# Modulation products of two bodies in one block of 128 records, with a second buffer for the odd half

### What does this kernel compute?

```python
def adaln_params(c, w_ada, b_ada):
    m = jax.nn.silu(c) @ w_ada + b_ada           # (9, 2048) @ (2048, 9 * 2048)
    return jnp.split(m[:, None, :], 3 * N_SUBLAYERS, axis=-1)

sh1, sc1, gt1, sh2, sc2, gt2, sh3, sc3, gt3 = adaln_params(c, w_ada, b_ada)
x = x + MACARON * gt1 * swiglu(modulate(x, g_ffn1, sh1, sc1), w1_ffn1, w3_ffn1, w2_ffn1)
heads, state = mixer(modulate(x, g_mix, sh2, sc2))
x = x + gt2 * (heads @ w_out)
x = x + MACARON * gt3 * swiglu(modulate(x, g_ffn2, sh3, sc3), w1_ffn2, w3_ffn2, w2_ffn2)
```

### What does the change do?

TensorE does both halves of a group at the start of the even body, one after the other; the odd body has none. The even half stays in `adaw`; the odd half gets a buffer of its own, `ada2`, on the memory of `hf` and `sq`, with a semaphore of its own. Those tiles, and `rev` in them, are in use until the opening stage is over, so the first odd load waits for `h_ready` and for the store of `rev`. The place of the loads in SyncE's program is as before, and what they wait for of `ada_used` is shifted by one half.

```diff
+        ada2 = at("ada2", [P, 2, KT * P], F32, mix0 + 6 * HEADS * T * 4)
+        assert 2 * KT * P * 4 <= 2 * 2 * SQL * T * 4
...
             def ada_pair(seg, i, odd, group):
 
-                if isinstance(i, int) and seg.pair0 + i == 0:
+                if isinstance(i, int) and seg.pair0 + i < 2:
                     sp.wait_ge(S["ada_used"], 2 * STEPS0)
+                    if odd:
+                        sp.wait_ge(S["h_ready"], STEPS0)
+                        sp.wait_ge(S["rev_stored"], 16)
                 else:
-                    sp.wait_ge(S["ada_used"], 2 * STEPS0 + seg.pair0 + i)
+                    sp.wait_ge(S["ada_used"], 2 * STEPS0 + seg.pair0 - 1 + i)
                 for j in range(2):
-                    sp.dma_start(adaw[:, j, :], w_ada[bass.ds(2 * KT + 2 * seg.pair0 + GROUP * group + 2 * j + odd, 1), :, :]
-                                 .rearrange("a p n -> p (a n)")).then_inc(S["ada_landed"], 16)
+                    sp.dma_start((ada2 if odd else adaw)[:, j, :], w_ada[bass.ds(2 * KT + 2 * seg.pair0 + GROUP * group + 2 * j + odd, 1), :, :]
+                                 .rearrange("a p n -> p (a n)")).then_inc(S[f"ada_landed{odd}"], 16)
...
-            def ada_body(seg, i, odd, group):
-                if not odd:
-                    pe.wait_ge(S["ada_turned"], group)
-                pe.wait_ge(S["ada_landed"], 32 * (seg.pair0 + 1) + 32 * i)
-                ada_slots(adaw[:, :, :], odd)
+            def ada_group_of(group):
+
+                pe.wait_ge(S["ada_turned"], group)
+                for odd in range(2):
+                    pe.wait_ge(S[f"ada_landed{odd}"], 32 * (group - 2 * KT // GROUP + 1))
+                    ada_slots((ada2 if odd else adaw)[:, :, :], odd)
 
             def pair(seg, i, mid_b=None, ada=None):
-                if seg.ada:
-                    ada_body(seg, i, *ada)
+                if ada is not None:
+                    ada_group_of(ada)
...
                 for i in range(2):
-                    pair(seg, i, None, (i, g))
+                    pair(seg, i, None, None if i else g)
                 with pe.Fori(1, seg.bodies // 2) as i:
-                    pair(seg, 2 * i, None, (0, i + g))
-                    pair(seg, 2 * i + 1, None, (1, i + g))
+                    pair(seg, 2 * i, None, i + g)
+                    pair(seg, 2 * i + 1)
```

More of the change, by code:

```diff
@@ L363, in decoder_layer @@
         ss2 = pairs[2]
-        names = """ld_small ld_x w_landed0 w_landed1 hi_ready lo_ready w_used acc_a_read acc_b_read ada_landed
+        names = """ld_small ld_x w_landed0 w_landed1 hi_ready lo_ready w_used acc_a_read acc_b_read ada_landed0 ada_landed1
             adax_landed0 adax_landed1 adax_landed2 ada_used ada_turned ada_fin first_done
```

### Where does the old version spend its time?

How to read it: one execution, slowest core, us unless ns; L and a number is a source line. 1 busy time by engine, 2 the same in 40 slices (tenths; PEclk the granted TensorE clock), 3 DMA queues, 4 the chain that set the end, 5 groups by cost and what they waited for, 6 DMA issues and landing times.

```text
span 2536.1 us, 56636 instructions
## 1 busy us (share of the span) xinstructions
PE 2440.4 (96%) x23023; PEld 2326.4 (92%) x23023; DVE 1166.4 (46%) x1811; ACT 898.1 (35%) x1098; POOL 45.2 (2%) x87
## 2 busy tenths in 40 slices
PE   5899999999999999799999998989999999999999
PEld 4799999999999999799888765979999999999999
DVE  2343444444444445675344434564445444454444
ACT  2332322332223234564244323453333333333332
POOL 0032000000000000000000000000000000000000
PEclk8999999999999999899999999989999999999999
DMA  8988777777787765558889998533444444444444
GB/s 320 401 323 299 291 288 292 288 279 277 296 309 279 280 228 165 196 184 309 324 317 345 358 371 328 187 133 136 166 162 167 164 166 166 160 170 166 165 165 153
DMA packets 140004, 619.48 MB, mean 244 GB/s; under 512 B 17896, under 2 KB 24320, under 8 KB 90736
## 3 DMA queue, kind: packets, MB, share of 16 engines
q1 hardware_dynamic: 135792, 608.54, 65.3%
q0 software_dynamic: 4096, 9.27, 1.0%
HBM read 608.29 MB, written 11.03 MB: 244 GB/s over the span
## 4 chain that ended last, share of the span: by engine, by line
PE 89%; DMA 6%; DVE 2%; SPq 2%; ACT 1%; issue 1%; ACTq 0%
PE banks L707 26%; PE banks L708 25%; PE banks L709 25%; PE banks L628 5%; DMA adax<-in_w_ada_dram 2%; PE banks L862 1%; PE banks L866 1%; DMA raw<-in_w_in_dram 1%; SPq L535 1%; DMA kv_b<-in_wink_dram 1%; PE banks L804 1%; DMA adaw<-in_w_ada_dram 1%; PE banks L800 0%; PE banks L675 0%; PE banks L974 0%
## 5 line engine op out<-in xcount | busy, mean ns | idle before, releaser
L707 PE MATMUL banks<-h_hi,w_hi 128*128 128x288 f32 x3696 | 1099.5, 297 | 27.6 <-DVE h_lo L1332 21.4
L708 PE MATMUL banks<-h_lo,w_hi 128*128 128x288 f32 x3696 | 1093.5, 296 | 0.0
L709 PE MATMUL banks<-h_hi,w_lo 128*128 128x288 f32 x3696 | 1092.7, 296 | 0.0
L1300 DVE TENSOR_TENSOR w_lo<-raw,w_hi 128x1024 fp32r<-128x1024 f32 (+2 forms) x670 | 764.3, 1182 | 607.0 <-ACT w_hi L1037 600.5
L1037 ACT ACTIVATE w_hi<-raw 128x1024 fp32r<-128x1024 f32 (+2 forms) x670 | 673.2, 1026 | 938.1 <-PE banks L709 564.8
L707 PEld LDWEIGHTS banks<-h_hi,w_hi 128*128 128x128 f32 x3696 | 698.2, 189 | 52.0 <-issue 48.5
L708 PEld LDWEIGHTS banks<-h_lo,w_hi 128*128 128x128 f32 x3696 | 698.1, 189 | 0.7
L709 PEld LDWEIGHTS banks<-h_hi,w_lo 128*128 128x128 f32 x3696 | 697.7, 189 | 0.0
L707 PE MATMUL banks<-g_hi,w_hi 128*128 128x288 f32 x1376 | 408.6, 297 | 0.0
L708 PE MATMUL banks<-g_lo,w_hi 128*128 128x288 f32 x1376 | 406.7, 296 | 0.0
L709 PE MATMUL banks<-g_hi,w_lo 128*128 128x288 f32 x1376 | 406.6, 295 | 0.0
(11 more groups left out here) (223 smaller groups left out, 1095.3 us busy)
## 6 DMA issues: line engine op xcount, KB each, us to landing
raw<-in_w_dram SPq DMA_DIRECT2D x166, 1024.0 KB, 4.8
adaw<-in_w_ada_dram SPq DMA_DIRECT2D x112, 1024.0 KB, 6.7
raw<-in_w_dram SPq DMA_DIRECT2D x64, 896.0 KB, 4.5
raw<-in_w_in_dram SPq DMA_DIRECT2D x49, 1024.0 KB, 7.7
adax<-in_w_ada_dram SPq DMA_DIRECT2D x32, 1024.0 KB, 12.8
raw<-in_w_dram SPq DMA_DIRECT2D x32, 960.0 KB, 4.8
raw<-in_w_out_dram SPq DMA_DIRECT2D x16, 1024.0 KB, 4.8
kv_a<-in_vpool_dram SPq DMA_DIRECT2D x36, 256.0 KB, 4.7
```

Source lines behind the costliest of these rows:

```text
L707: pe.matmul(bank[:, 0:T], hi, m_hi[:, k, :], start=k == 0, stop=False)
L708: pe.matmul(bank[:, 0:T], hi, m_lo[:, k, :], start=False, stop=False)
L709: last = pe.matmul(bank[:, 0:T], lo, m_hi[:, k, :], start=False, stop=k == nk - 1)
L1300: dve.tensor_tensor(w_lo[:, r, a:b], raw[:, r, a:b], w_hi[:, r, a:b].bitcast(F32), ALU.subtract).then_inc(S["lo_ready"], 1)
```

### What were the times without the change?

| | |
|---|---|
| median of 3 runs | 2542.79 us (2542.13 to 2543.57) |
| profiled execution: its own time | 2538.05 us |
| profiled execution: span | 2536.1 us |
| mean granted TensorE clock | 0.986 |
| PE busy | 2440.4 us, 96% |
| DVE busy / ACT busy | 1166.4 us, 46% / 898.1 us, 35% |
| L628, modulation records on `adaw` | x3584, busy 109.4 us |
| DMA | mean 244 GB/s over the span |

### What was expected?

The prediction took TensorE as the bound where the change acts and summed 2543 + 105 (first wait) + 167 (27 later waits) - 9 (saved switches) = 2806 us, with 2740 to 2850 us in 8 of 10 cases.

### Did it help?

Slower: a run takes 12.5% more time than it did.

| | before | after |
|---|---|---|
| median of 4 runs each, us | 2543.18 (2542.13 to 2543.90) | 2861.09 (2859.42 to 2865.34) |
| ratio | | 1.1249, 95% interval 1.1235 to 1.1263 |
| profiled span, us | 2536.1 | 2863.7 |
| mean granted TensorE clock | 0.986 | 0.935 |
| TensorE (PE) waiting for DMA into `adaw` or `ada2` | 1.2 us | 263.3 us, 28 times |

The change costs 318 us. Where it prints `ada<-in_w_ada_dram`, the tile is `ada2`.

What follows compares the result with a forecast made beforehand.

Steps and rivals of the forecast that it cites:

- The first odd load stands behind the store of `rev`: Opening stage: odd half issued at about 230 us, landing near 238, wanted at 132.1; about 105 us, once.
- The other 27 odd halves are queued behind the second body's weights: Each later group: odd half lands 10.4 us after the weights' issue; TensorE stands about 6.2 us each, 167 us in all.
- Fewer switches between the two kinds of product: Steady body: one long block takes 4.10 us against 4.42 for two; 0.32 us less in 28 groups, 9 us.
- The clock shouldn't add much: after a wait of 12.36 us the matmuls run at 0.14 us at once: TensorE behind the new waits: matmuls at full speed at once, so no clock term in the sum.

### Why was the prediction right on the waits and wrong on the time?

The kernel slowed by 318 us, from 2543.2 to 2861.1 us (ratio 1.1249, interval 1.1235 to 1.1263), because each odd half of the modulation weights is loaded too late for the joined block. TensorE waits for it 263.3 us in all, and its clock falls in those waits, which costs about 66 us more (47 in the records behind the waits, an estimated 19 in the products after them). Forecast were 2806 us and a range up to 2850: the direction and the two waits held, the term for the clock did not, the sum was 55 us short, and the time lies outside the range. The waits themselves came out 10 us shorter than forecast (262 us against 272), which hid a part of the missing 66.

- **The first odd load stands behind the store of `rev`**, a table that lay in the new buffer's memory and that GpSimd stores only after 64 small loads; forecast about 105 us, once. Held: TensorE waited 102.0 us, and with `rev` moved, so that the store needn't be waited for, that wait was 11.1 us and the kernel took 2773.4 us, 88 us less.
- **The other 27 odd halves are queued behind the second body's weights**, about 2 us before the block; forecast 6.2 us each, 167 us. Held: 6.0 us each, 161 us. Two small things in the working are to be set right: the block begins 407.19 - 404.81 = 2.4 us after the weights' issue, where the sum used 2.3, and the 2.8 us for each further MB had no row beside it. At the 429 GB/s of such a wait in the changed kernel a MB takes 2.4 us, and 4.8 + 2 x 2.4 = 9.6 us from the issue is what was measured within 0.2 us (9.8). With the order of the loads changed on top of the moved `rev`, so that each odd half is issued about a body earlier, the kernel took 2541.6 us against 2773.4, and no group but the first waited. Both had the second buffer; it was the place in the queue that mattered.
- **Fewer switches between the two kinds of product** save 0.32 us a group, forecast 9 us. Held in the steady groups: with the early loads, two bodies take 29.22 us with one block of 128 records and 29.56 with two blocks of 64, 0.34 us less. The whole kernels took 2541.6 and 2550.3 us, but those 8.7 us hold other things too, and are no clean measure of the switches. With long blocks and early loads the kernel is not measurably faster than before (ratio 0.9989, interval 0.9976 to 1.0002): the first group still waits 5.6 us, and with the slow work behind that wait it takes back about 8 us of the 9.5.
- **"The clock shouldn't add much: after a wait of 12.36 us the matmuls run at 0.14 us at once"**: this step failed. The term was set to nothing and is about 66 us. In a steady group the granted clock behind the wait is 0.50 (1.2 GHz), the 64 records of the odd half take 3.64 us instead of 1.95, and the next products 0.24 instead of 0.133 us; over all 28 groups a record of the odd half takes 419 ns in the mean instead of 273. With spare products run inside the wait the clock stayed at 1.00, the records took 1.95 us, and the kernel took 2809.7 us, 51 us less, with more work done.

The failed step was a misreading. The row `106.12 12.36 DMA adax<-in_w_ada_dram` is from the chain of waits: it says that the transfer took 12.36 us on the chain that ended last, not that TensorE stood still so long. These rows of the kernel before (stretches: length, busy us of PE, PEld, DVE, ACT and POOL, clock, DMA share, GB/s) show what TensorE did:

```profile
106.20:114.90 8.70, 8.70 (x164) 8.14 (x164) 1.81 (x6) 1.55 (x3) 0.00 (x0) 1.00 1.03 400
114.90:118.40 3.50, 0.07 (x4) 0.00 (x0) 1.91 (x3) 1.69 (x4) 0.00 (x0) 1.00 1.03 388
118.40:120.50 2.10, 1.97 (x65) 1.78 (x65) 0.00 (x0) 0.00 (x0) 0.00 (x0) 1.00 1.06 399
```

It was busy until 114.9 us and idle for 3.5 us, so the row bears on a wait of 3.5 us and not on one of 12.36 us, and none of the forecast waits was that short. The same trace had a better precedent in its own timeline of TensorE, in the opening stage (start us, length us, what, [idle before]):

```profile
29.07 3.64 PE L628 MATMUL banks<-adax,sc 128*32 128x128 f32 x64 [8.24 <-DMA adax<-in_w_ada_dram]
36.77 3.64 PE L628 MATMUL banks<-adax,sc 128*32 128x128 f32 x64 [4.05 <-DMA adax<-in_w_ada_dram]
...
75.12 1.95 PE L628 MATMUL banks<-adax,sc 128*32 128x128 f32 x64
81.94 3.22 PE L628 MATMUL banks<-adax,sc 128*32 128x128 f32 x64 [4.86 <-DMA adax<-in_w_ada_dram]
```

Behind an idle time of 8.24 us the same 64 records took 3.64 us. The row at 36.77 says nothing of its own about 4.05 us, since the granted clock had stayed at 0.50 from the wait before. The nearest case is the last pair: the records took 1.95 us at 75.12 and, behind 4.86 us of idle time, 3.22 us at 81.94. With 27 x (3.22 - 1.95) = 34 us for the records alone the sum would have been 2840 us, with 27 x (3.64 - 1.95) = 46 us it would have been 2852, and with the slow products behind them about 2859 to 2871, against 2861 measured. The Trainium skill, "TensorE: Matmul & The Clock Gate", section "HAM oscillation — how this bites in real kernels", describes a kernel whose wait for each tile's load sets the clock back each time, so that it pays the transition once for every tile. The trace agrees: 0.50 behind the wait, group after group, 28 odd halves at 419 ns a record in the mean.

### What carries over to other kernels?

A second buffer prefetches nothing unless the load's place in its queue moves too: look up when the load is issued and what stands ahead of it, and set that against the moment of use. Before work is joined, list all operands that the joined block needs at its start; the last of them now sets the time. To a forecast wait of TensorE, add what the same trace shows of records behind idle times of that length, and take the idle time from TensorE's own timeline, not from a transfer's length on the chain.

### What did the runs show of the hardware?

- A short wait of TensorE can be paid for after it: in a wait of 5.74 us the granted clock was 1.00 in the stretch from 827.6 to 831.0 us and 0.65 on average from 831.0 to 833.3, and it was back at 1.00 only about 5 us after work had begun. The slow part cost 2.4 us (1.7 in the records, 0.7 in the products) on top of 5.74 us of waiting.
- Behind an idle time of 3.55 us both outcomes occur, at the same place in the opening stage. The first row is from the kernel before, the second from the one with `rev` moved:

```profile
118.53 1.96 PE L628 MATMUL banks<-adax,sc 128*32 128x128 f32 x64 [3.55 <-DMA adax<-in_w_ada_dram]
117.93 3.42 PE L633 MATMUL banks<-adax,sc 128*32 128x128 f32 x64 [3.55 <-DMA adax<-in_w_ada_dram]
```

- Work that nobody needs can make a kernel faster: some 5.6 us of spare products in each of 28 waits took the time from 2861.1 to 2809.7 us.
